# Norm sums added up off TensorE, values projected token-major, and the samples' attention spread out, in a decoder step

**Profile.** One profiled execution on the slowest core, in us unless ns is written; L12 is line 12 of the kernel. 1 busy time (PEld: TensorE's weight loads), 2 busy tenths in 40 slices (PEclk: granted clock), 3 DMA queues, 4 the chain that ended last, 5 costly groups with the idle time before them and its releaser, 6 DMA issues.

```text
span 1919.7 us, 31734 instructions; the slowest of 8 cores (1910.7 to 1919.7 us)
## 1 busy us (share of the span) xinstructions
PE 1795.8 (94%) x11055; PEld 1022.7 (53%) x11055; DVE 753.8 (39%) x1469; ACT 665.1 (35%) x1305; POOL 108.3 (6%) x212
## 2 busy tenths in 40 slices
PE   5999999999999989889879689999999999999995
PEld 2555555555555555555545445555555555555553
DVE  2332111322356667668535444444562221113322
ACT  3441100332266576576335432222342111003321
POOL 2000000100000000000000100000000000000001
PEclk8999999999999999999889889999999999999998
DMA  9688536954632416126223574343234877846563
GB/s 196 130 158 152 125 61 152 168 98 80 136 62 64 71 30 121 20 51 129 67 67 79 86 192 102 64 93 65 57 101 89 165 158 137 152 84 137 123 115 96
DMA packets 48586, 203.23 MB, mean 106 GB/s; under 512 B 7600, under 2 KB 16432, under 8 KB 42288
## 3 DMA queue, kind: packets, MB, share of 16 engines
q0 software_dynamic: 25632, 108.01, 35.3%
q1 hardware_dynamic: 22800, 93.20, 16.4%
HBM read 278.93 MB, written 74.24 MB: 184 GB/s over the span
## 4 chain that ended last, share of the span: by engine, by line
PE 85%; ACT 5%; DVE 4%; issue 3%; DMA 2%; POOL 0%; ACTq 0%; DVEq 0%; POOLq 0%; SPq 0%
PE ps L426 32%; PE ps L449 16%; PE ps L600 12%; PE ps L1146 9%; PE ps L1149 4%; PE ps L689 2%; PE ps L327 2%; PE ps L749 2%; PE ps L654 1%; PE ps L1212 1%; ACT bfr L324 1%; DMA R<-x_t 1%; PE ps L1010 1%; PE ps L640 1%; DMA pmk<-R 1%
## 5 line engine op out<-in xcount | busy, mean ns | idle before, releaser
L426 PE MATMUL ps<-hT,WB 128*128 128x416 bf16 (+1 forms) x3520 | 625.1, 338 | 6.5 <-DVE hT L339 6.5
L426 PEld LDWEIGHTS ps<-hT,WB 128*128 128x128 bf16 x3520 | 344.9, 98 | 277.9 <-issue 13.4
L449 PE MATMUL ps<-R,WB 128*128 128x416 bf16 (+1 forms) x1760 | 310.4, 337 | 0.0
L440 ACT ACTIVATE f32r<-ps 128x416 f32<-128x416 f32 (+1 forms) x220 | 112.3, 513 | 567.0 <-PE ps L426 537.9
L441 DVE TENSOR_TENSOR R<-ps,f32r 128x416 bf16<-128x416 f32 (+1 forms) x220 | 128.8, 585 | 435.5 <-PE ps L426 314.2
L600 PE MATMUL ps<-hT,WB 128*128 128x416 bf16 (+1 forms) x1320 | 253.3, 343 | 4.1 <-DVE R L617 3.2
L449 PEld LDWEIGHTS ps<-R,WB 128*128 128x128 bf16 x1760 | 172.2, 98 | 133.2
L1146 PE MATMUL ps<-hT,WB 128*128 128x416 bf16 (+1 forms) x960 | 188.9, 340 | 1.5 <-ACT R L1152 1.5
L600 PEld LDWEIGHTS ps<-hT,WB 128*128 128x128 bf16 x1320 | 126.6, 99 | 103.7 <-issue 13.0
L324 ACT ACTIVATE bfr<-R 128x416 bf16<-128x416 f32 (+4 forms) x185 | 98.0, 542 | 196.7 <-DVE R L455 107.7
L455 DVE SCALAR_TENSOR_TENSOR R<-ps,R 128x416 f32<-128x416 f32 x80 | 46.8, 585 | 255.6 <-PE ps L449 191.8
(11 more groups left out here) (192 smaller groups left out, 1535.1 us busy)
## 6 DMA issues: line engine op xcount, KB each, us to landing
WB<-w1gu POOLq DMA_DIRECT2D x44, 512.0 KB, 9.8
WB<-w2gu POOLq DMA_DIRECT2D x44, 512.0 KB, 7.3
sw2v<-cw2v SPq DMA_DIRECT2D x60, 256.0 KB, 6.6
sw2k<-cw2k SPq DMA_DIRECT2D x60, 256.0 KB, 6.3
WB<-w1d POOLq DMA_DIRECT2D x16, 704.0 KB, 7.1
WB<-w2d POOLq DMA_DIRECT2D x16, 704.0 KB, 7.7
WB<-w_mrg POOLq DMA_DIRECT2D x8, 1152.0 KB, 11.3
WB<-w_att POOLq DMA_DIRECT2D x11, 768.0 KB, 9.0
```

Of the source, the lines that this page charges most:

```text
L426: P.op(PE, lambda e: e.matmul(p_.t[:, :n], lhsT=wv[:, c, j2 * 128:(j2 + 1) * 128], rhs=hT[:, c, t0:t0 + n], start=(c == 0), stop=(c == 7)) ...
L440: P.op(ACT, lambda e, sg=sg, pg=pg: e.activation(out=sg.t[:, :n], in_=pg.t[:, :n], func=AF.Silu), reads=[pg.d], writes=[sg.d])
L449: P.op(PE, lambda e, j=j: e.matmul(pd.t[:, :n], lhsT=dv[:, j, :], rhs=act[:, j, si * 416:si * 416 + n], start=(j == 0), stop=(j == NJ - 1) ...
```

**Starting point.**

- median of 3 runs: 1919.96 us (1919.77 to 2248.24)
- the profiled execution's own time: 1921.48 us, span of the slowest core 1919.7 us
- span of the cores: 1910.7 to 1919.7 us
- busy: PE, DVE, ACT, POOL: 1795.8 (94%), 753.8 (39%), 665.1 (35%), 108.3 (6%) us
- chain that ended last: PE 85%, ACT 5%, DVE 4%, issue 3%, DMA 2%
- PE busy in the first 25 us, and in the last 40: 7.57 us, 20.43 us

**Computes.**

```python
def rmsnorm(x, g):
    return x * rsqrt(mean(x * x, axis=-1) + EPS) * g

x = x + 0.5 * half_ffn(x, g_ff1, ...)             # SwiGLU, 1024 -> 2816 -> 1024
qa, ka, va, hq, hf, hi, mq, zg = split_in(rmsnorm(x, g_mix) @ w_in)
# A: dilated causal window attention, 3 groups (window, dilation) = (128,1), (512,4), (2048,16),
#    4 heads of 128 each; the last keys and values of each group are outputs too
att = combine_groups(...)
# B: HGRN2 recurrence, 4 heads, chunks of 64
# C: cross attention into 256 memory tokens, 4 heads
x = x + (gate_a * (att @ w_ba) + gate_b * (hgo @ w_bb) + gate_c * (memo @ w_bc)) @ w_o
x = x + 0.5 * half_ffn(x, g_ff2, ...)
y = rmsnorm(x, g_final)
# the 4 sample tokens do the same against cached keys, values and states
```

**Modification.** The diff has several parts. For 17 of the 20 group norms (all but groups 0 to 2 of the first norm) the squares are added up in f32 in a buffer, on VectorE or, behind the output projection, on GpSimd; the last addition writes bf16, and a single product with the ones is made one or two steps later. Values are projected token-major, with 128 tokens of hT as stationary matrix (taken at a stride of 1, 4 or 16 tokens) and the weights as moving one, so that nothing is transposed; an extra product gives the samples' values. All 12 kvg buffers have places of their own: two are loaded before the memory attention, six behind it and four in the last unit; the samples' attention is stepped through once bg has ended in the last unit and goes on between the products of the merge's first block, with its scores and its value products in different steps. The memory's values are made before its keys, the merge weights come in two transfers into buffers of another layout, and the second of them is loaded ahead. The cut diff (where `accb` is given the squares are added up):

```diff
...
+    class Sq_sum:
+        def __init__(self, ti, accb=None, eng=DVE):
+            self.ti, self.pb, self.todo, self.acc, self.eng, self.n = ti, psN.next(), [], accb, eng, G[ti]
+        def chunk(self, c, d_src):
+            src, n = xv(self.ti)[:, c, :], self.n
+            sb = self.acc if self.acc is not None and c == 0 else bfr.next()
+            P.op(ACT, lambda e: e.activation(out=sb.t[:, :n], in_=src, func=AF.Square, scale=1.0 / 32), reads=[d_src], writes=[sb.d])
+            self.todo.append((c, sb))
+            if len(self.todo) > 1:
+                self.one()
+        def one(self):
+            c, sb = self.todo.pop(0)
+            n, pb, ac = self.n, self.pb, self.acc
+            if ac is None:
+                P.op(PE, lambda e: e.matmul(pb.t[:, :n], lhsT=ones_b, rhs=sb.t[:, :n], start=(c == 0), stop=(c == 7)), reads=[sb.d, d_one], writes=[pb.d])
+            elif c > 0:
+                to = ac
+                if c == 7:
+                    to = self.fin = sb
+                P.op(self.eng, lambda e: e.tensor_tensor(out=to.t[:, :n], in0=ac.t[:, :n], in1=sb.t[:, :n], op=ALU.add), reads=[sb.d, ac.d], writes=[to.d])
+        def total(self):
+            while self.todo:
+                self.one()
+            yield
+            if self.acc is not None:
+                if self.eng == POOL:
+                    yield
+                n, pb, f = self.n, self.pb, self.fin
+                P.op(PE, lambda e: e.matmul(pb.t[:, :n], lhsT=ones_b, rhs=f.t[:, :n], start=True, stop=True), reads=[f.d, d_one], writes=[pb.d])
+                yield
+        def end(self, gcol, dst_of, done=None, engs=(DVE,) * 8):
+            yield from self.total()
+            yield from norm_rest(self.ti, gcol, dst_of, self.pb, done, engs)
...
+    def norm_gen(ti, gcol, dst_of, done=None, accb=None):
+        sq = Sq_sum(ti, accb)
         for c in range(8):
-            mms.append(nsq(xv(ti)[:, c, :], n, dxh[ti][c // 4] if ti < 3 and gcol is gf1 else dx[ti], pb, c))
+            sq.chunk(c, dxh[ti][c // 4] if ti < 3 and gcol is gf1 else dx[ti])
             yield
-            if c >= 2:
-                mms[c - 2]()
-        mms[6]()
-        mms[7]()
-        yield
-        yield from norm_rest(ti, gcol, dst_of, pb, done)
+        yield from sq.end(gcol, dst_of, done)
...
+    accs0 = [Buf(R2[:, (20 + i) * 1248:(20 + i) * 1248 + 832].bitcast(F32)) for i in range(2)]
+    accs1 = [Buf(R2[:, 7168 + i * 832:8000 + i * 832].bitcast(F32)) for i in range(2)]
...
+        dsts = ((A_["q"], A_["dq"]), (A_["k"], A_["dk"]))
         for ti in range(NG):
             n, t0 = G[ti], GT[ti]
-            for kidx in range(3):
+            for kidx in range(2):
                 pb = psA.next()
                 for c in range(8):
                     P.op(PE, lambda e, c=c, pb=pb, kidx=kidx, n=n, t0=t0: e.matmul(pb.t[:, :n], lhsT=w3[:, kidx, c, :], rhs=hT[:, c, t0:t0 + n],
@@ -602,20 +636,43 @@
                          reads=[wb.d, dh[ti][c]], writes=[pb.d])
                 perm_sink(A_, dsts[kidx][0], dsts[kidx][1], kidx, s, g, ti, pb)
                 yield
+        dil = WIN[g][1]
+        nb = (T // dil) // 128
         for q4 in range(4):
-            tp = psA.next()
-            tpv = tp.t[:].bitcast(BF16)
-            for j in range(4):
-                tile = q4 * 4 + j
-                P.op(PE, lambda e, j=j, tile=tile, tpv=tpv: e.transpose(out=tpv[:, j * 128:(j + 1) * 128], in_=vTs[:, tile * 128:(tile + 1) * 128], identity=ident_b),
-                     reads=[d_vT, dc], writes=[tp.d])
-            ov = A_["v"][:, q4 * 4:q4 * 4 + 4, :]
-            iv = tpv[:, 0:512].rearrange("p (i n) -> p i n", i=4)
+            pb = psA.next()
+            for i in range(4):
+                r, b = divmod(q4 * 4 + i, nb)
+                t0 = r + dil * 128 * b
+                rd = [[d[c] for k_, d in enumerate(dh) if GT[k_] <= t0 + dil * 127 and t0 < GT[k_] + G[k_]] for c in range(8)]
+                for c in range(8):
+                    P.op(PE, lambda e, c=c, pb=pb, i=i, t0=t0: e.matmul(pb.t[:, i * 128:(i + 1) * 128], lhsT=hT[:, c, t0:t0 + dil * 127 + 1:dil], rhs=w3[:, 2, c, :],
+                                                                        start=(c == 0), stop=(c == 7)),
+                         reads=[wb.d] + rd[c], writes=[pb.d])
+            v_sink(A_, s, g, q4, pb)
+            yield
+        pb = psA.next()
+        for c in range(8):
+            P.op(PE, lambda e, c=c, pb=pb: e.matmul(pb.t[:, 0:NS], lhsT=w3[:, 2, c, :], rhs=hT[:, c, T:NT], start=(c == 0), stop=(c == 7)),
+                 reads=[wb.d, dh[4][c]], writes=[pb.d])
+        P.op(ACT, lambda e: e.copy(out=zs[:, 24 + g * 4 + s, :], in_=pb.t[:, 0:NS]), reads=[pb.d], writes=[d_zs])
+        yield
+    def v_sink(A_, s, g, q4, pb):
+        def cp(o, i, rd, w):
             if q4 % 2 == 0:
-                P.op(ACT, lambda e, ov=ov, iv=iv: e.copy(out=ov, in_=iv), reads=[tp.d], writes=[A_["dv"]])
+                P.op(ACT, lambda e: e.copy(out=o, in_=i), reads=rd, writes=w)
             else:
-                P.op(DVE, lambda e, ov=ov, iv=iv: e.tensor_copy(out=ov, in_=iv), reads=[tp.d], writes=[A_["dv"]])
-            yield
+                P.op(DVE, lambda e: e.tensor_copy(out=o, in_=i), reads=rd, writes=w)
+        cp(A_["v"][:, q4 * 4:q4 * 4 + 4, :], pb.t[:, :].rearrange("p (i n) -> p i n", i=4), [pb.d], [A_["dv"]])
+        if g == 0 and q4 < 3:
+            return
+        lo = 0 if g == 2 else 384
+        sb = vst_r.next()
+        cp(sb.t[:, lo:512], pb.t[:, lo:512], [pb.d], [sb.d])
+        dst = pwv[g][s, 0 if g == 0 else q4]
+        P.dma(SP, lambda e: e.dma_start(out=dst, in_=sb.t[:, lo:512]), reads=[sb.d])
+        out_deps.append(sb.d)
...
-    kvg_a = [Buf(r1a(i * 2048, 2048)) for i in range(6)] + [Buf(r1a(24576 + i * 2048, 2048)) for i in range(2)]
-    kvg_r = Ring(kvg_a)
-    mst_r = Ring([Buf(r1a(73088 + i * 2048, 2048, F32)) for i in range(2)])
+    kvg_a = [Buf(WB[:, 8192 + i * 1024:9216 + i * 1024]) for i in range(2)] + [Buf(r1a(o, 2048)) for o in [64896 + i * 2048 for i in range(6)] + [i * 2048 for i in range(4)]]
+    mst_r = Ring([Buf(r1a(o, 2048, F32)) for o in (73088, 75136, 60800, 62848)])
...
+        P.dma(POOL, lambda e: e.dma_start(out=wMV.t, in_=w_mkv[1]), writes=[wMV.d])
         P.dma(POOL, lambda e: e.dma_start(out=wHI.t, in_=w_mkv[0]), writes=[wHI.d])
-        P.dma(POOL, lambda e: e.dma_start(out=wMV.t, in_=w_mkv[1]), writes=[wMV.d])
         yield from delay(5)
         yield from mem_kv()
         overlay([b.d for b in kvm_r.bufs], [d_memT] + [b.d for b in mst_r.bufs])
         overlay([b.d for r_ in (ptm_r, mqT_r) for b in r_.bufs], [d_mhT])
-        P.dma(POOL, lambda e: e.dma_start(out=wHI.t, in_=w_mq), writes=[wHI.d])
         for b in range(NS):
             load_kvm(b)
-        yield from delay(3)
-        yield from pipe([mem_one(wHI, wHI.t.rearrange("p (c n) -> p c n", c=8), hh, ti) for ti in (4, 0, 1, 2, 3) for hh in range(4)], 1,
-                        chain(delay(6), *[mem_sample(b) for b in range(NS)]))
+        overlay([b.d for b in kvg_a[0:2]], [wHI.d])
+        for i in range(2):
+            load_kvg(i)
+        yield from pipe([mem_one(wMV, wMV.t.rearrange("p (c n) -> p c n", c=8), hh, ti) for ti in (4, 0, 1, 2, 3) for hh in range(4)], 1,
+                        chain(delay(6), *[mem_sample(b) for b in range(NS)], kvg_behind_kvm()))
...
+    def kvg_behind_kvm():
+        overlay([b.d for b in kvg_a[2:8]], [b.d for b in kvm_r.bufs])
+        for i in range(2, 8):
+            load_kvg(i)
+            yield
...
+        back = iter(())
         for i in range(12):
-            if i % 2 == 0:
-                yield
-            att_sample_one(i, kvg_b.pop(i), qs_b, pts, ob)
-            if i + 8 < 12:
-                load_kvg(i + 8)
+            one = att_sample_one(i, kvg_b.pop(i), qs_b, pts, ob)
+            next(one)
+            next(back, None)
+            back = one
+            yield
+        next(back, None)
+        yield
...
+    def merge(smp):
         for dp in range(8):
             wb = pre_m.pop(0) if pre_m else load_mrg(dp)
             for ti in range(NG):
-                merge_one(wb, ti, dp)
+                if ti == 3 and dp == 0:
+                    run(smp)
+                    overlay(d_mT + dx, mem_new)
+                for _ in merge_one(wb, ti, dp):
+                    next(smp, None)
+                    next(smp, None)
                 issue_bulk(1, [d_mT[0]])
...
+            sq = Sq_sum(ti, accs0[ti % 2], POOL)
             for dpo in range(8):
                 out_one(ws[dpo // 4], dpo, ti)
                 next(pend, None)
-                sq.chunk(dpo)
+                sq.chunk(dpo, dx[ti])
...
+    norms = {ti: norm_gen(ti, gf1, to_h, None, accs0[0] if ti > 2 else None) for ti in range(NG)}
+    nx = norms_then([0, 1, 2], gmx, to_h, None, accs1[0])
...
+            sqs[ti] = Sq_sum(ti, accs1[ti - 3])
+        sqs[ti].chunk(dp, dx[ti])
         if dp == 7:
```

(119 more changed lines are left out.)

59 lines of the change are left out of this document (19 added, 40 removed).

**After the run.** The edit saved 1.6% of the run time.

The changed kernel takes 1888.82 us (median), against 1919.87 us before beside it: the ratio is 0.9835 with a 95% interval of 0.9813 to 0.9858. That is 31.7 us less. In some executions the cores of one die show a lower granted clock and take longer (2114.66 us at 0.84 to 0.85 in one of the changed kernel); the ratios leave these out.

A forecast was written before the change was run, and what follows sets the result against it. TensorE was taken to bound the kernel, hardly stopping in the feed-forward stages and idling 48 of 460 us in the mixer. The sum was 1920 - 21 - 7 - 9 - 13 - 6 + 4 = 1868 us, range 1843 to 1894.

The forecast's parts named there:

- 4 back for new waits: Whole kernel: 4 us set against the gains, for new waits and the longer end.
- The samples' attention becomes filler: Mixer's last part: its separate stage becomes filler, taking back 13 us of 27 idle and 6 us of clock cost.
- 119 products at a slot of 0.175 us, 21 us: Norms: 17 of 20 groups give up seven of eight products with the ones, taking 21 us off TensorE.
- The values are worth 16 us: Mixer values: token-major products at 55 ns save 7 us in 12 units; transposes' waits and 60 casts gone, 9 us.
- The way to slower: Values: loading hT at 4 or 16 tokens takes three times a contiguous load, 113 us more, time about 1980 us.

**Why the prediction was near, and which step failed.**

The forecast was 1868 us by four terms (norms 21 us, values 16, samples' attention 19, and 4 back for new waits), and the kernel took 1888.8 us, inside the range and 21 us above its likeliest case. The gain of 31.7 us (1.65%) stayed short of the 2% for which the prediction gave 0.74. The main cause is one part of the change that works against the others: the samples' attention was interleaved with the merge. With that one part taken out, the samples run before the merge, the same kernel took 1865.3 us and gained 55.3 us. The interleaving costs 23.6 us.

That the time still fell into the range is in part luck, since errors of both signs met. Taken apart by differences of runs, the norms brought about 12 us (forecast 21), the values about 25 (forecast 16), the rest of the change about 18, and the interleaving took 23.6. These figures add up to the measured gain by the way they were got, each is uncertain by 5 us or more, and the values and norms may share some of theirs.

**"The samples' attention becomes filler": failed.** The prediction took the separate stage as idle time to be filled, counted 19 us for it, and allowed 4 us for all new waits and the longer end. What brought about that much was not filling, but the other rearrangement of loads and steps. In a kernel that kept only this (eight products per norm, values channel-major and the samples ahead of the merge again), mixer and merge were 21.3 us shorter than in the kernel before, and the samples' stretch fell from 18.5 to 8.9 us; the whole kernel gained 10.4 us, since its other stages were some 8 us longer. In the changed kernel nine of the twelve steps were put between the merge's gate products. The gates need Sigmoid and the samples Exp on the same ScalarE, and the trace shows a table load of 1.28 us at each turn, 11 in the merge where there was one. TensorE works in its order, so a value product that waits for its Exp holds up the gate products behind it: 14.3 us of waits in the merge. And the clock was low: in the six pairs of gate and branch products from 1057.13 to 1098.88 us the granted clock was 0.58, with idle spells and single-column products before each pair, and eight products took 2.73 us (the level of 1.2 GHz) instead of 1.40 (2.4 GHz). The first of the six pairs starts at the low level with the samples run before the merge, too. With Sigmoid in place of the samples' Exp in the merge, and nothing else changed, the kernel was 15.7 us faster and the six pairs took 27.0 instead of 41.75 us. So the cause is shown and not only argued; the remainder, some 8 us, is mostly one wait of 5.85 us behind the attention's last division, and a shorter spell at 1.2 GHz. Where only five steps stood in the merge (with the values channel-major), it took 270.0 us; with nine it took 279.8, with none 252.4.

The Trainium skill, in "ScalarE: Activation LUTs", section "What ACT_TABLE_LOAD costs", gives about 1283 ns for the load and counts 2.66 us per switch of table sets with a drain. By this trace the load agrees (1.28 us), and the drain doesn't show between neighbours: a Sigmoid of 0.52 us from 1066.97 is followed by the next load at 1067.50. The measurement decides.

**"119 products at a slot of 0.175 us, 21 us": right on the price, but part of it went elsewhere.** With eight products per group again the changed kernel took 19.8 us more; but those products run in a tighter form than in the kernel before. Stage by stage against the kernel before it was less: 9.7 us up to the mixer (1.6 of it from the start), 2.2 in the output projection, 5.6 in the second feed-forward stage, and 4.0 given back at the end, 13.5 us in all, or 12 without the start. In the output projection 35 products fell away, 6 us by their slots; its granted clock was 0.95 instead of 1.00, and TensorE waited 4.8 us there for GpSimd's last additions. So a lower clock, waits and the longer end took about 8 us of the 21, where the prediction put 4 against all of them. At the end VectorE works in its order, too. In the changed kernel the last square is done at 1862.77 us, and its addition starts 7 us later, because it stands behind the scaling of the group before, which alternates with GpSimd:

```profile
1862.54 0.64 DVE L350 SCALAR_TENSOR_TENSOR R<-R,vec,f32r 128x416 f32<-128x416 f32 x1
...
1869.36 0.65 DVE L350 SCALAR_TENSOR_TENSOR R<-R,vec,f32r 128x416 f32<-128x416 f32 x1 [1.37 <-POOL R L348]
1869.92 0.56 DVE L387 TENSOR_TENSOR bfr<-R,bfr 128x388 bf16<-128x388 f32 x1
```

That an addition placed ahead of this scaling would give the 4 us back was not tried.

**"The values are worth 16 us": right in mechanism, somewhat too small.** The prediction counted 7 us of slots on TensorE and 9 us of waits for the transposes. The products run at the 55 ns that the transposes showed (55.6 ns at a stride of 4 tokens, 62.5 at 16). Between two kernels that differ in the values and the norms alone, with the samples ahead of the merge in both, the mixer up to the samples had 7.4 us less of busy time and 10.8 us less of idle time on TensorE with the values token-major; by the whole times the values came to about 25 us, so 20 to 25 is as near as the runs tell. The 60 casts that VectorE and ScalarE no longer make were only counted in the waits of the transposes. Which of their other waits went with them wasn't isolated.

**The way to slower, a strided load of three times the time, did not happen.** The stride of 16 costs 7 ns on each of 512 products, 3.5 us, and not the 0.11 us on each of 1024 products, 113 us in all, of the warning in the prediction. The Trainium skill, in "TensorE: Matmul & The Clock Gate", section "Back-to-back issue gap", has about 81 ns per product of 128 columns in a sustained row of load and product; by an estimate from that figure, a unit's 128 products would take 10.4 us, more than the 7.8 us of the old form, and the change would lose there. Here they took 55.6 to 62.5 ns each, so the row of this kernel was the better guide.

What stays open: how the rest (early loads, order of the memory attention, scores and value products in different steps) divides its gain, since no run took these apart.

**What to carry to other kernels.**

Before independent work is put between another stage's products as filler, ask which function ScalarE holds in that stage: two streams with functions of different tables cost a load at every turn, and engines that work in order pass the wait on. Compare the filler's own length when it stands alone (nine steps in 4 us here) with what a wait inside a dense stage costs in clock as well. And when one part of a change is undone to price it, look at whether the other parts still stand in the same place: here the values' price was 11.7 us or 20 to 25, by how many of the samples' steps had slipped ahead of the merge.

**What was unexpected of the hardware.**

A table load of 1.28 us, eleven times, is 14 us of ScalarE, an engine that was busy for 35% of the span. With ten of them taken out (12.8 us), TensorE got 14.7 us of the six pairs back, and not only as idle time: 8.0 us were waits and 6.7 the clock, whose granted share was 0.79 in that stretch instead of 0.58. In the changed kernel full speed (1.57 us of duration for a group of eight, 1.40 from start to start) came back only with the products that had no sample step between them. A stationary matrix read at a stride of 16 elements of bf16 costs 12% more per product than one at a stride of 1 or 4 (62.5 against 55.8 and 55.6 ns).
